# Index selection shared by two engines: VectorE marks, ScalarE sums the marks

## The edit

The tiles 6, 7 and 8 (896, 1024 and 544 columns) are only marked by VectorE (1 where the score is below the trial), without a count. ScalarE then copies the marks onto themselves and accumulates their sum. The other four tiles are marked and counted by VectorE as before, with "below" in the place of "at least". The comparison of the counts and the update of the threshold move from the end of a round to the head of the next, where VectorE first waits for ScalarE's three sums of the round before.

In ScalarE's order the sums of a round inside an attention block come at the end of that step; those of the rounds between blocks come after all projections of the stage and the outputs' high parts are evicted, and ahead of the key and value rows.

```diff
+ACT_TILES = [t for t in INDEX_TILES if t >= NT - 2]
+DVE_TILES = [t for t in INDEX_TILES if t not in ACT_TILES]
+def most_below(t):
+    return float(tile_spec("D", t)[3] - N_SEL[t])
...
 # ScalarE, attend(), end of each step s
+                    if kind == "C":
+                        for part in select_parts(block, s):
+                            count_below(part)
...
+            def count_below(part):
+                if part >= BITS:
+                    return
+                for a, t in enumerate(ACT_TILES):
+                    n = INDEX_TILES.index(t)
+                    act.wait_ge(S["marked"], len(ACT_TILES) * part + a + 1)
+                    nq, _, _, nk, _, _ = tile_spec("D", t)
+                    cols = slice(MASK_AT[t], MASK_AT[t] + nk)
+                    act.activation(sel_mask[0:nq, cols], sel_mask[0:nq, cols], ACT.Copy,
+                                   accum_out=n_found[0:nq, n:n + 1]).then_inc(S["counted"], 1)
...
 # ScalarE, stage_copies()
                 for n in range(3 * proj_part(proj, kv)["units"] if proj else 0):
                     projected(at_proj, proj, kv, n)
...
+                if proj == "C":
+                    for s in ("outputs", None):
+                        for part in select_parts(nb, s):
+                            count_below(part)
...
                 if kv:
                     key_value_rows(at_proj, proj)
...
 # VectorE, select(part)
-                elif part < BITS:
-                    step(dve.tensor_scalar(trial[:, :], threshold[:, :], 1 << (BITS - 1 - part), None, ALU.bitwise_xor))
+                elif part <= BITS:
+                    dve.wait_ge(S["counted"], len(ACT_TILES) * part)
+                    step(dve.tensor_tensor(enough[:, :], n_found[:, :], n_most[:, :], ALU.is_le))
                     settle()
+                    step(dve.copy_predicated(threshold[:, :], enough[:, :], trial[:, :]))
+                    settle()
+                    if part < BITS:
+                        dve.tensor_scalar(trial[:, :], threshold[:, :], 1 << (BITS - 1 - part), None, ALU.bitwise_xor).then_inc(S["trial"], 1)
                 if part < BITS:
-                    for n, t in enumerate(INDEX_TILES):
+                    dve.wait_ge(S["trial"], part + 1)
+                    for t in ACT_TILES:
...
+                        dve.tensor_scalar(sel_mask[0:nq, cols], acc_s[0:nq, cols], trial[0:nq, n:n + 1].bitcast(F32),
+                                          None, ALU.is_lt).then_inc(S["marked"], 1)
+                    for t in DVE_TILES:
...
                         step(dve.tensor_scalar(sel_mask[0:nq, cols], acc_s[0:nq, cols], trial[0:nq, n:n + 1].bitcast(F32),
-                                               None, ALU.is_ge, ALU.add, accum_out=n_found[0:nq, n:n + 1]))
-                    settle()
-                    step(dve.tensor_tensor(enough[:, :], n_found[:, :], n_sel[:, :], ALU.is_ge))
-                    settle()
-                    step(dve.copy_predicated(threshold[:, :], enough[:, :], trial[:, :]))
+                                               None, ALU.is_lt, ALU.add, accum_out=n_found[0:nq, n:n + 1]))
                     settle()
                     return
```

More of the change, by code:

```diff
@@ L447, in build @@
             equal, run = sb("equal", [P, SEQ], stack=odd), sb("run", [P, SEQ], stack=odd)
-            n_sel = sb("n_sel", [P, N_IDX], stack=odd)
+            n_sel, n_most = sb("n_sel", [P, N_IDX], stack=odd), sb("n_most", [P, N_IDX], stack=odd)
             n_found, n_left = sb("n_found", [P, N_IDX], stack=odd), sb("n_left", [P, N_IDX], stack=odd)
@@ L483, in build @@
                  "ot_done", "low", "cache_hi", "negmax", "exps", "probs", "pv", "onorm", "oth", "otl", "bias_ld", "bias_ok", "rms",
-                 "onfin", "dve", "pool", "sinkexp", "relu", "acc", "select", "ln_mm", "ln_yc", "ln_sq",
+                 "onfin", "dve", "pool", "sinkexp", "relu", "acc", "select", "trial", "marked", "counted", "ln_mm", "ln_yc", "ln_sq",
                  "ln_sd", "ln_rs", "ln_xn", "ln_x", "ln_xh", "ln_lo", "ln_res", "gate", "hid", "hidh", "hidl",
@@ L1731, in stage_copies @@
             def stage_copies(name, at, at_proj, at_down):
-                _, att, b, proj, _, kv = STAGES[name]
+                _, att, b, proj, nb, kv = STAGES[name]
                 if att:
@@ L2060, in select @@
                     step(dve.memset(threshold[:, :], -1))
-                    step(dve.memset(trial[:, :], 0))
                     step(dve.memset(n_found[:, :], 0.0))
@@ L2064, in select @@
                         step(dve.memset(n_sel[:, n:n + 1], float(N_SEL[t])))
+                        step(dve.memset(n_most[:, n:n + 1], most_below(t)))
                     settle()
-                elif part < BITS:
-                    step(dve.tensor_scalar(trial[:, :], threshold[:, :], 1 << (BITS - 1 - part), None, ALU.bitwise_xor))
+                    dve.memset(trial[:, :], 0).then_inc(S["trial"], 1)
+                elif part <= BITS:
+                    dve.wait_ge(S["counted"], len(ACT_TILES) * part)
+                    step(dve.tensor_tensor(enough[:, :], n_found[:, :], n_most[:, :], ALU.is_le))
                     settle()
+                    step(dve.copy_predicated(threshold[:, :], enough[:, :], trial[:, :]))
+                    settle()
+                    if part < BITS:
+                        dve.tensor_scalar(trial[:, :], threshold[:, :], 1 << (BITS - 1 - part), None, ALU.bitwise_xor).then_inc(S["trial"], 1)
                 if part < BITS:
-                    for n, t in enumerate(INDEX_TILES):
+                    dve.wait_ge(S["trial"], part + 1)
+                    for t in ACT_TILES:
+                        n = INDEX_TILES.index(t)
+                        nq, _, _, nk, _, _ = tile_spec("D", t)
+                        cols = slice(MASK_AT[t], MASK_AT[t] + nk)
+                        dve.tensor_scalar(sel_mask[0:nq, cols], acc_s[0:nq, cols], trial[0:nq, n:n + 1].bitcast(F32),
+                                          None, ALU.is_lt).then_inc(S["marked"], 1)
+                    for t in DVE_TILES:
+                        n = INDEX_TILES.index(t)
                         nq, _, _, nk, _, _ = tile_spec("D", t)
```

## The computation

```python
def dsa_attend(q, q_idx, w_idx, q_pos, k, v, k_idx, k_pos, t5_d, n_sel):
    dots = jnp.einsum('bqhe,bke->bqhk', q_idx, k_idx, ...) * (D_IDX ** -0.5)
    score = jnp.einsum('bqh,bqhk->bqk', w_idx * (H_IDX ** -0.5), jax.nn.relu(dots))
    score = jnp.where(chunk_visible(q_pos, k_pos), score, NEG)
    _, sel = lax.top_k(score, n_sel)          # n_sel = 256 (prompt), 136 (sample)
    ...                                       # attention over the selected keys only
```

## The kernel as it stood

| what | before |
|---|---|
| time, median | 3189.47 us |
| span of the profiled execution | 3188.7 us |
| PE busy | 2968.2 us (93%) |
| DVE (VectorE) busy | 1422.7 us (45%) |
| ACT (ScalarE) busy | 931.5 us (29%) |
| chain that ended last, PE / DVE / ACT | 79% / 13% / 4% |
| DVE sel_mask L2073 in that chain | 5% |
| L2073, 224 sweeps, busy | 191.0 us |
| one round's seven sweeps, in the chain | 5.99 us |

### One profiled run, no edit

One profiled execution on the slowest core, in us unless ns is written; L12 is line 12 of the kernel. 1 busy time (PEld: TensorE's weight loads), 2 busy tenths in 40 slices (PEclk: granted clock), 3 DMA queues, 4 the chain that ended last, 5 costly groups with the idle time before them and its releaser, 6 DMA issues.

```text
span 3188.7 us, 47584 instructions
## 1 busy us (share of the span) xinstructions
PE 2968.2 (93%) x17994; PEld 2783.2 (87%) x18097; DVE 1422.7 (45%) x3335; ACT 931.5 (29%) x2279; POOL 772.9 (24%) x403
## 2 busy tenths in 40 slices
PE   7999999989999999999867787999989999999997
PEld 6999999979999999998646565788879999999995
DVE  3666544143222333224498987444562333222224
ACT  3777766131000000002522232444440000000014
POOL 2000002223333333432011111112023333433330
PEclk9999999999999999999876665999999999999998
DMA  5122122201111111110000010110011111111111
GB/s 145 49 80 62 55 59 87 74 28 47 47 46 42 44 46 39 48 51 17 12 19 17 18 31 1 28 29 28 7 32 44 44 46 39 48 51 43 42 33 55
DMA packets 209707, 138.13 MB, mean 43 GB/s; under 512 B 28082, under 2 KB 189554, under 8 KB 209586
## 3 DMA queue, kind: packets, MB, share of 16 engines
q1 hardware_dynamic: 208930, 136.27, 14.4%
q10 hardware_dynamic: 656, 0.26, 0.0%
HBM read 116.77 MB, written 19.71 MB: 43 GB/s over the span
## 4 chain that ended last, share of the span: by engine, by line
PE 79%; DVE 13%; ACT 4%; issue 2%; DMA 0%; POOL 0%; DVEq 0%; ACTq 0%; POOLq 0%
PE ps L1085 22%; PE ps L1087 21%; PE ps L1086 21%; DVE sel_mask L2073 5%; PE ps L1376 3%; PE ps L1197 3%; PE ps L1474 2%; PE ps L1355 1%; DVE Y L2249 1%; PE ps L1109 1%; PE ps L1343 1%; PE ps L1344 1%; DVE yc L2441 1%; DVE Hl L2475 1%; DVE sd L2437 1%
## 5 line engine op out<-in xcount | busy, mean ns | idle before, releaser
L1085 PE MATMUL ps<-Xh,w_hi 128*128 128x352 f32 (+3 forms) x3216 | 1057.6, 329 | 41.7 <-DVE Xl L2446 24.9
L1087 PE MATMUL ps<-Xh,w_lo 128*128 128x352 f32 (+3 forms) x3216 | 1042.7, 324 | 0.0
L1086 PE MATMUL ps<-Xl,w_hi 128*128 128x352 f32 (+3 forms) x3216 | 1042.1, 324 | 0.0
L916 POOL TENSOR_TENSOR w_hi<-w_raw,zero 128x1024 fp32r<-128x1024 f32 x154 | 292.8, 1901 | 1744.8 <-PE ps L1087 1145.7
L1085 PEld LDWEIGHTS ps<-Xh,w_hi 128*128 128x128 f32 (+1 forms) x3216 | 609.8, 190 | 48.3 <-issue 32.1
L1086 PEld LDWEIGHTS ps<-Xl,w_hi 128*128 128x128 f32 (+1 forms) x3216 | 611.0, 190 | 1.0
L1087 PEld LDWEIGHTS ps<-Xh,w_lo 128*128 128x128 f32 (+1 forms) x3216 | 609.3, 189 | 0.5
L2473 DVE TENSOR_TENSOR hid_f<-ps,gate_s 128x352 f32<-128x352 f32 x132 | 69.2, 524 | 770.6 <-PE ps L1087 770.6
L918 POOL TENSOR_TENSOR w_lo<-w_raw,w_hi 128x1024 fp32r<-128x1024 f32 x154 | 375.0, 2435 | 12.1
L1085 PE MATMUL ps<-Hh,w_hi 128*128 128x352 f32 x1056 | 343.5, 325 | 9.7 <-DVE Hl L2475 9.7
L1087 PE MATMUL ps<-Hh,w_lo 128*128 128x352 f32 x1056 | 341.2, 323 | 0.0
(11 more groups left out here) (231 smaller groups left out, 3667.3 us busy)
## 6 DMA issues: line engine op xcount, KB each, us to landing
w_raw<-in_w_ffn_in_dram SPq DMA_DIRECT2D x176, 256.0 KB, 3.1
w_raw<-in_w_ffn_out_dram SPq DMA_DIRECT2D x88, 256.0 KB, 2.8
w_raw<-in_w_in_even_dram SPq DMA_DIRECT2D x48, 256.0 KB, 3.3
w_raw<-in_w_in_odd_dram SPq DMA_DIRECT2D x26, 256.0 KB, 3.5
x_in<-in_x_prompt_dram SPq DMA_DIRECT2D x8, 512.0 KB, 9.1
w_raw<-in_w_out_even_dram SPq DMA_DIRECT2D x16, 256.0 KB, 3.2
w_raw<-in_w_out_odd_dram SPq DMA_DIRECT2D x16, 256.0 KB, 3.2
out_dram<-Y SPq DMA_DIRECT2D x8, 512.0 KB, 2.7
```

The costliest lines, as they stand in the source:

```text
L916: pool.tensor_tensor(view(WH[w][:, :]), raw, zeros, ALU.add).then_inc(S["w_split"], 1)
L1085: pe.matmul(out, wh, hi, start=first, stop=False)
L1086: pe.matmul(out, wh, lo, start=False, stop=False)
L1087: return pe.matmul(out, wl, hi, start=False, stop=last)
```

## Forecast, written ahead of the run

Where the change acts, VectorE was taken to set the pace, with PE and ScalarE waiting for its rounds. The terms 11 + 9 + 1 - 4 + 8 gave +25 us, so 3214 us, range 3203 to 3225 us.

## Timing with the edit

New time over old: 1.0065, so slower.

The kernel with the change takes 3211.31 us (median of 4 runs, 3208.95 to 3212.48) against 3190.15 us in the same session before (3187.47 to 3192.79): ratio 1.0065, 95% interval 1.0052 to 1.0078. It is 21 us slower.

The account below looks back on a forecast made before the run.

Parts of the forecast that it names:

- A round gets 1.3 us shorter, about 38 us of VectorE work: VectorE's 32 rounds: taking the count off three of seven sweeps cuts a round from 6.6 to about 5.35 us.
- C0 +11, C2 +9, C1 +1: Rounds between blocks: sums stand behind ScalarE's projections, so C0 loses 11 us and C2 9; C1 loses 1.
- The sums take about 3 us: ScalarE, each round: three sums take about 3 us, from 1028 ns at 1024 columns, less than a round.
- The tails, from a block's ninth exponential to the last query projection, +8: Ends of three blocks: PE waits for the eviction behind step 8's sums, losing about 2.7 us each, +8.
- Inside blocks the gain isn't seen, but for 1.3 us in each first period, -4 in all: Attention blocks: only the first period of each of three blocks gains 1.3 us, -4; elsewhere scores come as late as before.
- PE's slack of 0.67 us is used up and VectorE's gain isn't seen: Attention blocks: sums ahead of the transposes' eviction delay values and scores, using PE's 0.67 us slack and hiding VectorE's gain.
- The way to the other side: Sums don't delay PE's evictions, 18 block rounds give -23 us, C0 and C2 lose 15: 3181 us; faster: 0.04.

## Looking back

### Why the prediction was right

The forecast was 3214 us (3203 to 3225), the measured time 3211.3 us, 21 us slower than before. The main cause, as forecast, is the place of ScalarE's sums in its own order. In the two stages with six rounds between blocks or ahead of the first, ScalarE takes the sums only after the last projection, and VectorE, which may not start a round without the sums of the one before, stands idle: for 22.4 us in C0 and for 17.2 us in C2. These two stretches got 11.0 and 8.6 us longer. With the same sums set among the projections, one round's after each, VectorE's waits for sums fell from 58.9 to 20.9 us in all and the kernel took 3182.4 us, 7 us less than before: the work and the hand-overs were the same, so the order is shown to be the cause.

Point by point:

- *A round gets 1.3 us shorter, about 38 us of VectorE work.* Right. Rounds follow every 5.33 us instead of 6.62, and VectorE is busy for 42 us less. With the sums left out altogether the kernel takes 3169.4 us, 19.6 us less than before, so half of those 38 us reach the end in that kernel. Where the rest is taken up was not followed step by step.
- *C0 +11, C2 +9, C1 +1.* Right: +10.97, +8.58 and +0.40 us. The first block, and in C1 and C2 the residual evictions, follow on VectorE's last round, so what that round comes later goes to the end. It is less than the waits (22.4 and 17.2 us), since each round is also 1.3 us shorter and, in C0, the kernel before had a small operation of 2.26 us where the kernel after has 0.17.
- *The sums take about 3 us.* They take 2.6 (1624.6 to 1627.2 us); the mean at 1024 columns is 1044 ns. They are shorter than a round of 5.33 us, and where rounds run back to back in C0 VectorE waits for none of them.
- *The tails, from a block's ninth exponential to the last query projection, +8.* Right, +8.0 us (2.34, 3.38 and 2.32). PE waits 2.77 us for an eviction that stands behind the sums, 0.18 us before. With the sums among the projections and the tails' rounds left to VectorE alone, the three tails together take 6.3 us less than with all rounds shared.
- *Inside blocks the gain isn't seen, but for 1.3 us in each first period, -4 in all.* The total was right (-4.8 us) and its parts were not. The gain comes in the first block (-3.05), and in the second and third only -0.72 and -1.02 us are left, for a reason that the prediction didn't have: the update moved to the head of the round, and at the first round of these two blocks its small operations land beside GpSimd's weight split and take 0.90 and 2.19 us (0.85 and 2.19 in the third block) instead of 0.17. With the update moved and nothing handed to ScalarE the two blocks took 2.0 and 1.7 us more and the kernel 3191.9 us, a ratio of 1.0014; with those two updates done ahead of the residual evictions it was 3186.8 us again. Held against that kernel with only the update moved, the rounds shared with ScalarE gained 2.8 us in each of these blocks (45.68 to 42.92 us in the second), and would have gained 4.2 (to 41.50 us) with the sums left out. So the step "PE's slack of 0.67 us is used up and VectorE's gain isn't seen" was too strong: the sums ahead of the evictions take back 1.4 us of 4.2, not all of it. That two mis-sized terms, 3.8 us of loss left out and 4.7 us of gain denied (4.8 measured and 3.8 lost beside GpSimd, less the 3.9 forecast), nearly cancelled is luck.

The way to the other side was put at 3181 us and needed the sums not to delay PE's evictions, and C0 and C2 to lose less. Neither happened, but that it was a matter of order and not of the idea is borne out: with the sums among the projections, the tails' rounds left to VectorE, the two updates moved clear of GpSimd's splits and the two rounds beside them left to VectorE, the kernel took 3173.8 us, a ratio to before of 0.9955 (0.9942 to 0.9968).

Spreading the three sums of a round over two steps gained nothing (3183.0 us against 3182.4), which was not foreseen: at the end of a block VectorE then waited 1.83 and 3.78 us for the last of them. Nor did two tiles instead of three on ScalarE, on top of that (3182.3 us): the blocks got 2.8 us shorter and C0 2.4 us longer.

Open: the best time is 4 us over that of the kernel without any sums. Its trace puts that much into the first block, 43.85 us against 39.81: three marks without a count in its first round take 5.43 us beside GpSimd's weight split, 1.75 elsewhere. No run cleared that place, so what the kernel would gain by it isn't shown. Nor is it shown what the two rounds left to VectorE beside GpSimd's splits are worth in the kernel's time: with and without that last edit it took 3173.8 and 3175.7 us, and the intervals overlap.

### What to carry to other kernels

Work moved to an idle engine can cost far more by where it stands in that engine's order than by its length: before moving it, write down what stands ahead of it there, and when that is done. If the result is awaited each round, one late hand-over makes the other engine stand for its whole wait (22.4 us here, 11 of which reached the end), however short the task (2.6 us).

When small operations or faster forms are moved, look at what GpSimd does in that stretch of the timeline: the same 0.17 us operation took 2.19 us there, and the slower counting sweep kept the block shorter (40.8 instead of 42.3 us). An edit that shifts the work in time can also move a stretch into such a collision that was clear of it before, as it did with the first block here.

### What the runs showed of the hardware

A VectorE sweep with a count, f32 in and bf16 out, takes 1274 ns at 1024 columns, and the same sweep without a count 748 ns, so 0.53 us for a count of one number a row. From 896 to 1024 columns the plain sweep grows by 62 ns (from 686) and the counting one by 133 (from 1141). The Trainium skill, "VectorE: DVE Perf Modes", section "The perf-mode tier table", gives `tensor_scalar` on fp32 in SBUF twice the base rate; the trace agrees in that the plain sweep takes less than half as long for a further column as the counting one. The trace names the counting sweep as another operation, for which the table has no row.

VectorE and GpSimd held each other up in an all-or-nothing way. Operations of seven int32 columns went from 0.17 to 0.90 and 2.19 us, each ending with GpSimd's operation; three plain marks went from 1.75 to 4.51 us and, in the first block, to 5.43 us, and GpSimd's second operation beside them from 2.35 to 2.60 us both times; counting sweeps were not touched (1.01 us at 768 columns). The Trainium skill, "SBUF — State Buffer", section "SBUF: two separate sides", says that GpSimd shares a port pair with VectorE, where VectorE is in a two-port mode or, against a GpSimd operation that reads SBUF, has two inputs in SBUF, by an exclusive lock held for the whole instruction. The traces agree: plain sweeps wait, counting ones don't, the comparison with its two inputs waits too, and the small operations' wait lasts until GpSimd's is done (1733.05 and 1735.48 us against 1733.03 and 1735.46), though they have seven columns only. Which mode VectorE was in no trace shows.
